# Adaptive modulation: products summed on GpSimd in the first mixers, the matrix in buffers of its own

## The chip, the cores and the metric

The kernel runs on one core of one Trainium2 chip, as one launch. The metric is the device time in microseconds (us). Before the change, three runs took 3637.04, 3640.06 and 3642.09 us; the median is 3640.06.

## What is computed

Two transformer blocks follow each other on 512 tokens of width 1024, in float32. Block one has two mixers (a gated linear attention, "gla", and sliding-window attention with sinks), a join of both through gates and two branch matrices, and a PEER layer: each token picks 128 of 16384 experts. Block two has other mixers and another PEER layer, and its norms are modulated by a vector that hangs on a conditioning vector `c` alone:

```python
c_act = jax.nn.silu(c)                       # c: (1, 1024)
mod = (c_act @ w_ada[l] + b_ada[l])[:, None, :]      # w_ada: (1, 1024, 6144), 25 MB
shift1, scale1, gate1, shift2, scale2, gate2 = jnp.split(mod, 6, axis=-1)
h = rms_norm(x, g_mix[l]) * (1.0 + scale1) + shift1
```

So `mod` needs nothing of block one, and is first needed at block two's first norm.

## The kernel before, in words

Tokens are in four blocks of 128. The activations of a norm are kept turned (features on partitions) in a high and a low part, `HTh` and `HTl`, and each weight matrix is brought in units of 128x2048 numbers (1 MB) through `ring`, a ring of R = 2 slots. ScalarE (`split_hi`, L267) writes a unit's high part, VectorE (`split_lo`, L275) its low part from the slot and the high part, and the slot is then free; TensorE does three products per pair (L292). The parts have two buffers. Each engine runs one fixed list of instructions in order; SyncE (SP) issues nearly all DMAs, in its own order, and waits in that order too. Eight PSUM banks are taken in turn by `bank`; a bank in `held` is passed over.

The list of stages is: norm 1; gla projections gl, gq, gk, gv (`gla_pe` and the like, from 28 us); the scan; sliding attention; the join (`join_pe`, `join_dve`: four units gb, four wb, four wo, 488 to 626 us); the norm before PEER one (p1n, `Norm`); its eight query units (641 to 730 us); then PEER one.

In PEER one, `peer_order` writes one order by hand for all engines. It lays 128 half units "up" (24 products over 384 tokens each, two to an expert unit) between VectorE's work of choosing experts ("pick"), of spreading the gates ("spread") and of dots with gathered expert rows for token block 0 ("dot", L1612). The same order serves PEER two, with the same code (class `Peer`, nq = 16 for one and 8 for two).

The modulation rides in PEER one: after each odd "up" of expert units 0 to 52, `mod_sp`, `mod_pe`, `mod_act` and `mod_dve` do their step n. `mod_fetch` brings 1024x128 numbers (512 KB) into one of two buffers in `scr`, and TensorE sums 8 products of 128x128 by 128x1 into one column of a held bank (`mod_pe`), 48 times. GpSimd has little to do in block one before PEER: three memsets, and `row_kept` (L1706), a copy of the norm's first row block that the norm's third row on VectorE waits for. In PEER it issues the gathers of expert rows (L1734). Their buffers `UR` are four in PEER one (one place is taken by the modulation) and five in PEER two.

Of the kernel before, what the change touches and what calls it, by code (L numbers as in the profile page):

```python
# [12 lines left out]
ALU = mybir.AluOpType  # L13
# [90 lines left out]
def build(nc, inp, out, at, gbuf, hbuf, xbuf, mod_d):  # L104
    with ExitStack() as ctx:
# [34 lines left out]
        dm_mw = [steps(f"ada_landed{i}") for i in range(3)]  # L140
# [310 lines left out]

        U = number

        def gla_sp(e, w):
            w.wait_ge(*at_point("turned", "n1", NB - 1))
            w.wait_ge(*at_point("ht", "n1"))
            s = steps("gla_small_landed")
            e.dma_start(WK[0:16, :], flat2("w_gk2")).then_inc(s.sem, s.up(by=16))
            e.dma_start(WK[16:17, :], inp["b_gk"]).then_inc(s.sem, s.up(("gla_gate_weights",), by=16))
            sp_row(e, "gla_norm_gain", gn, row("gla_norm_g"))  # L460
            for m in range(U["gl", 0], U["sqkv", 0]):
                load(e, w, m + R + 1)

        def gla_pool(e, w):
# [3 lines left out]
            e.memset(st, 0.0).then_inc(G.sem, G.up(("state_zero",)))  # L468
            w.wait_ge(*at_point("bt_done"))
            e.memset(LA, 0.0).then_inc(G.sem, G.up(("att_zero",)))  # L470

        def gla_pe(e, w):
# [3 lines left out]
            for name in ("gq", "gk"):  # L476
                for s in range(2):
# [3 lines left out]
                    cols_major(e, w, (name, s, 1), v, 128, ("used", m))  # L481
                if name == "gq":
# [5 lines left out]
            for s in range(4):  # L488
                m = U["gv", s]
                v = unit(w, m)  # L490
                for blk in range(NB):
                    rows_major(e, w, ("gv", s, blk), v, 256, blk, *([("used", m)] if blk == NB - 1 else []))
            w.wait_ge(*at_point("la", NB - 1))
            for h in range(4):
                ps = bank(w, ("bt", h))
                for blk in range(NB):
                    names = [("ps", ("bt", h)), ("bt_done",)] if blk == NB - 1 else []
                    matmuls(e, ps[:, blk * 128:(blk + 1) * 128], [(LA[:, blk, h * 128:(h + 1) * 128], c("u64"))], *names)
            for s in range(4):
# [38 lines left out]
        def gla_act(e, w):  # L538
# [26 lines left out]
            e.activation(A4, A4, ACT.Exp).then_inc(A.sem, A.up(("e4",)))  # L565
            for s in range(4):
# [19 lines left out]
        def gla_dve(e, w):  # L586
# [36 lines left out]
            for s in range(4):  # L623
                split_lo(e, w, U["gr", s] + 1)
            for blk in (1, 3):
# [309 lines left out]
        def sp_join(e, w):  # L935
            w.wait_ge(*at_point("pv_pe", NB - 1))
            sp_row(e, "ffn_gain", at_(14336, D), row("norm_ffn_g"))
            for m in range(U["gb", 0], U["wo", 0]):
                load(e, w, m + R + 1)
            w.wait_ge(*at_point("merged"))  # L940
# [3 lines left out]
            for m in range(U["wo", 0], U["p1q", 0]):  # L944
                load(e, w, m + R + 1)

        def join_pe(e, w):
            for s in range(4):
# [3 lines left out]
                cols_major(e, w, ("gb", s, 1), v, 128, ("used", m))  # L952
            w.wait_ge(*at_point("ob_low"))
# [64 lines left out]


        MO = 22528  # L1020
        mw = [at_(MO + 1024 * k, 1024).rearrange("p (c n) -> p c n", c=NC) for k in range(2)]
        bd, md = at_(MO + 3072, 48), at_(MO + 3136, 48)
        mrows = at_(MO + 3200, 128)
        ct = at_(26624, 8)
# [9 lines left out]
        def mod_sp(e, w, n):  # L1034

            if n == 0:
                w.wait_ge(*at_point("joined", NB - 1))
                sp_small(e, "c_landed", ct, inp["c_2"])
                sp_small(e, "ada_bias", bd, inp["b_ada_2"])
                mod_fetch(e, w, 0)  # L1040
            if n + 1 < MOD_STEPS:
                mod_fetch(e, w, n + 1)
            if n == MOD_STEPS + 4:
                w.wait_ge(*at_point("mod_rows"))
                sp_small(e, "mod", mod_d.rearrange("(s n) -> s n", n=128), mrows[0:48, :])

        def mod_act(e, w, n):
            if n == 0:
                w.wait_ge(*at_point("c_landed"))
                e.activation(ct, ct, ACT.Silu).then_inc(A.sem, A.up(("c_act",)))  # L1050
            if n == MOD_STEPS + 2:
                put_act(e, w, ("modt",), mrows[0:48, :], psum(("modt",))[0:48, 0:128], ("mod_rows",))

        def mod_pe(e, w, n):
            if n == 0:
                w.wait_ge(*at_point("c_act"))
                bank(w, ("mods",))
                held.add(bank_of["mods",])
            if n < MOD_STEPS:
                w.wait_ge(*at_point("ada", n))  # L1060
                names = [("ps", ("mods",))] if n == MOD_STEPS - 1 else []
                matmuls(e, psum(("mods",))[:, n:n + 1], [(mw[n % 2][:, cc, :], ct[:, cc:cc + 1]) for cc in range(NC)],
                        ("mod_used", n), *names)
            if n == MOD_STEPS:
                held.discard(bank_of["mods",])
            if n == MOD_STEPS + 2:
# [1413 lines left out]
```

## Time and profile before

| what | value |
|---|---|
| median of three runs | 3640.06 us |
| profiled execution, its own time | 3644.23 us |
| its span | 3642.4 us |
| TensorE busy | 3414.6 us, 94% |
| VectorE busy | 2608.9 us, 72% |
| ScalarE busy | 1408.1 us, 39% |
| GpSimd busy | 828.3 us, 23% |
| TensorE clock granted, mean | 0.966 of full |

Busy times overlap, and the shares are means over stages with different limits; what bounds a stage is read from its own rows. In the profile, PE is TensorE's matmul and PEld its weight load, DVE is VectorE, ACT ScalarE, POOL GpSimd, and SPq the queue of SyncE. A float32 product appears as two instructions, so 8 products are x16.

### The profile page before, as it was taken

What the parts mean: (1) busy time and instruction counts of PE and PEld (TensorE: products, weight loads), DVE (VectorE), ACT (ScalarE), POOL (GpSimd) and SP (SyncE); (2) the same over time, 40 slices, a digit from 0 to 9 for tenths busy, and PEclk for the clock granted to TensorE, in tenths of its full rate; (3) what the DMA queues carried; (4) which work ended last, traced back from release to release, by engine and by line L of the source; (5) the groups of instructions that cost most, each with busy time, mean ns of one, the idle gap of its engine ahead of it and who ended that gap; (6) DMA issues with size and microseconds to landing.
All of it is one profiled execution on the core that took longest, in us unless ns stands there. A gap on an engine that the chain in (4) does not pass through costs nothing.

```text
span 3642.4 us, 47375 instructions
## 1 busy us (share of the span) xinstructions
PE 3414.6 (94%) x19255; PEld 3022.9 (83%) x19255; DVE 2608.9 (72%) x4526; ACT 1408.1 (39%) x1892; POOL 828.3 (23%) x534
## 2 busy tenths in 40 slices
PE   6999998989999999999999889789998899999998
PEld 5968678889999998788887776779988898888887
DVE  3346544268878796788888487549898797788887
ACT  4324542232322475333333435433332476333333
POOL 0000000003333331233332000002454341233332
PEclk9999999999999999999999899889999999999999
DMA  3202123249989899899997120216888799899996
GB/s 128 82 25 80 48 87 110 81 159 330 322 284 325 277 348 332 328 349 364 357 360 275 53 70 6 89 59 232 290 299 275 272 345 337 338 363 364 353 365 236
DMA packets 373517, 855.62 MB, mean 235 GB/s; under 512 B 22513, under 2 KB 237345, under 8 KB 340146
## 3 DMA queue, kind: packets, MB, share of 16 engines
q1 hardware_dynamic: 299570, 584.12, 45.6%
q0 software_dynamic: 73728, 268.47, 20.4%
q8 instruction: 151, 2.47, 0.3%
q14 instruction: 68, 0.56, 0.0%
HBM read 746.58 MB, written 105.93 MB: 234 GB/s over the span
## 4 chain that ended last, share of the span: by engine, by line
PE 70%; DVE 21%; ACT 4%; DMA 3%; issue 1%; SPq 1%; POOL 0%; DVEq 0%; POOLq 0%; ACTq 0%
PE ps L292 39%; PE ps L1374 28%; DVE parts L275 5%; DVE scr L1612 4%; DVE scr L1650 2%; DVE scr L1645 2%; PE ps L314 1%; DMA scr<-in_p_rows_u,cst 1%; DVE scr L2169 1%; ACT parts L267 1%; DVE scr L2167 1%; DVE scr L1589 1%; DMA ring<-in_peer_u 1%; ACT scr L1441 1%; ACT scr L320 1%
## 5 line engine op out<-in xcount | busy, mean ns | idle before, releaser
L292 PE MATMUL ps<-ht_hi,parts 128*128 128x384 f32 (+1 forms) x5008 | 1386.1, 353 | 61.3 <-DVE parts L275 57.1
L292 PEld LDWEIGHTS ps<-ht_hi,parts 128*128 128x128 f32 x5008 | 935.5, 192 | 108.3 <-DVE parts L275 62.8
L275 DVE TENSOR_TENSOR parts<-ring,parts 128x2048 fp32r<-128x2048 f32 (+1 forms) x317 | 724.0, 2285 | 381.2 <-ACT parts L267 380.9
L267 ACT ACTIVATE parts<-ring 128x2048 fp32r<-128x2048 f32 (+1 forms) x317 | 606.3, 1913 | 840.9 <-PE ps L1374 676.1
L292 PE MATMUL ps<-ht_lo,parts 128*128 128x384 f32 (+1 forms) x2504 | 877.4, 350 | 0.0
L1734 POOL DMA_INDIRECT scr<-in_p_rows_u,cst x256 | 433.3, 1692 | 974.2 <-DVE scr L1612 642.5
L320 ACT ACTIVATE scr<-ps 128x384 f32<-128x384 f32 (+2 forms) x497 | 244.2, 504 | 1037.0 <-PE ps L292 976.0
L1734 POOL DMA_INDIRECT scr<-in_peer_v,cst x256 | 375.4, 1467 | 766.4 <-DVE xres L1629 619.3
L1374 PE MATMUL ps<-parts,ht_lo 128*128 128x512 f32 x2304 | 529.1, 390 | 6.8 <-DVE ht_lo L1698 6.8
L1374 PE MATMUL ps<-parts,ht_hi 128*128 128x512 f32 x2304 | 529.3, 390 | 4.5 <-DVE ht_hi L1698 4.5
L1374 PEld LDWEIGHTS ps<-parts,ht_lo 128*128 128x128 f32 x2304 | 433.8, 188 | 97.1 <-DVE ht_lo L1698 7.3
L1374 PEld LDWEIGHTS ps<-parts,ht_hi 128*128 128x128 f32 x2304 | 433.8, 188 | 94.9 <-DVE ht_hi L1698 5.1
L292 PEld LDWEIGHTS ps<-ht_lo,parts 128*128 128x128 f32 x2504 | 482.1, 193 | 18.2 <-issue 0.2
L292 PE MATMUL ps<-scr 128*128 128x128 f16 (+8 forms) x3040 | 337.1, 267 | 46.6 <-DVE scr L1650 19.1
L292 PEld LDWEIGHTS ps<-scr 128*128 128x128 f16 (+3 forms) x3040 | 282.5, 148 | 100.1 <-issue 42.5
L1629 DVE SCALAR_TENSOR_TENSOR xres<-scr,cst,xres 128x1024 f32<-128x1024 f32 x255 | 327.5, 1284 | 27.4 <-DVE xres L1629 0.5
L292 PE MATMUL ps<-parts,ht_hi 128*128 128x256 f32 (+1 forms) x1792 | 330.3, 288 | 10.7 <-DVE parts L275 4.9
L1612 DVE SCALAR_TENSOR_TENSOR scr<-scr,xres 128x1024 f32<-128x1024 f32 x256 | 306.1, 1217 | 31.3 <-DMA scr<-in_p_rows_u,cst 31.3
L292 PEld LDWEIGHTS ps<-parts,ht_hi 128*128 128x128 f32 x1792 | 285.6, 196 | 12.6 <-DVE parts L275 5.1
L292 PE MATMUL ps<-parts,ht_lo 128*128 128x256 f32 (+1 forms) x896 | 257.0, 287 | 0.0
L1441 ACT ACTIVATE scr<-ps 128x512 f32<-128x512 f32 x192 | 195.1, 1160 | 27.1 <-PE ps L292 21.5
L1706 POOL COPY xres<-scr 128x1024 f32<-128x1024 f32 x2 | 4.0, 2025 | 848.1 <-DVE scr L399 486.5
(236 smaller groups left out, 2514.6 us busy)
## 6 DMA issues: line engine op xcount, KB each, us to landing
ring<-in_peer_u SPq DMA_DIRECT2D x128, 1024.0 KB, 8.5
ring<-in_peer_v SPq DMA_DIRECT2D x128, 1024.0 KB, 7.6
hbuf<-scr SPq DMA_DIRECT2D x128, 384.0 KB, 7.9
gbuf<-scr SPq DMA_DIRECT2D x96, 512.0 KB, 8.7
scr<-gbuf SPq DMA_DIRECT2D x64, 768.0 KB, 9.3
scr<-hbuf SPq DMA_DIRECT2D x64, 768.0 KB, 11.8
ring<-in_w_in SPq DMA_DIRECT2D x35, 1024.0 KB, 5.1
scr<-in_w_ada SPq DMA_DIRECT2D x48, 512.0 KB, 9.6
```

The source lines that it names most:

```text
L267: e.activation(halves(m)[0], slot_view(m)[:, 0:units[m][0]], ACT.Copy).then_inc(A.sem, A.up(("hi", m)))
L275: e.tensor_tensor(lo, slot_view(m)[:, 0:units[m][0]], hi.bitcast(F32), ALU.subtract).then_inc(V.sem, V.up(("lo", m), ("slot", m)))
L292: ins = e.matmul(ps, l, r, start=(i == 0), stop=(i == n - 1))
L314: ins = e.transpose(ps[:, j * 128:(j + 1) * 128], src, ident)
L320: e.activation(dst, src, func).then_inc(A.sem, A.up(("free", key), *names))
L1374: ins = e.matmul(PSt[:, b * 512:(b + 1) * 512], l, r, start=(u == 0 and k == 0), stop=(u == NU - 1 and k == 5), skip_group_check=True)
L1441: e.activation(self.GS[u % 2][:, :, t0:t0 + 4].rearrange("p i t -> p t i"), psum(key).rearrange("p (t i) -> p t i", t=4), ACT.Copy, scale= ...
L1612: e.scalar_tensor_tensor(out=ur, in0=ur, scalar=1.0, in1=X[:, 0, :], op0=ALU.mult, op1=ALU.mult, accum_out=self.HD[:, k:k + 1]).then_inc(V ...
L1629: ins = e.scalar_tensor_tensor(out=x0, in0=vr, scalar=wk, in1=x0, op0=ALU.mult, op1=ALU.add)
L1645: e.tensor_tensor(OH.rearrange("p r t (i d) -> p (r t) i d", d=2), bc(self.iota16.rearrange("p (i d) -> p i d", d=2).unsqueeze(1), [128, 1 ...
L1650: e.tensor_tensor(GO.rearrange("p x t (i d) -> p x t i d", d=2), bc(OH[:, 1:2, :, :].rearrange("p x t (i d) -> p x t i d", d=2), [128, 2, ...
L1734: e.indirect_dma_start(rows[k % len(rows)], None, table, bass.IndirectOffsetOnAxis(ap=self.EID[:, k:k + 1], axis=0)).then_inc(s.sem, s.up( ...
```

## The change

- `w_ada_2` is sent rearranged, as 24 units of 128x2048 (1 MB): unit s holds, on each partition p, the eight rows c*128+p and columns 256s to 256s+255.
- GpSimd does the sum over the eight row groups: `ada_pool` multiplies the unit by `silu(c)` (2048 wide, in place), adds its halves (1024, 512, 256 wide, each waiting for the one before) into one of four small buffers.
- TensorE only sums over partitions: `ada_pe` does two products of 128x128 by a column of ones per unit, into a held bank.
- Units 0 to 8 are done in gla (buffers: the residual's rows `Xt`), 9 to 23 in the join and the query units of PEER one (buffers: where the first mixer's turned output was). The places in TensorE's list are fixed: units 0 and 1 after gq unit 1, then one after each unit, unit 8 after the `bt` products; 9 and 10 after gb unit 1, then one after each unit to the third query unit.
- ScalarE's Silu of `c` moves ahead of gla; it waits for unit 8's sum before the first write of gr into `Xt`.
- SP issues `ada_load(s)` in its list after a ring load, and for s from the third of a part on waits for sum s-2.
- All mod steps leave PEER one's order, and `UR` has five buffers there too.

```diff
+        ADA = 24
+        ADA_PARTS = [(0, 9), (9, ADA)]
+        ada_in = [[Xt[:, 2048 * k:2048 * k + 2048] for k in range(2)], [at_(22016 + 2048 * k, 2048) for k in range(2)]]
+        ada_acc = [[at_(o + 256 * k, 256) for k in range(4)] for o in (24976, 15360)]
...
+        def ada_load(e, w, s):
+            a = ADA_PARTS[ada_part(s)][0]
+            k = (s - a) % 2
+            if s - a >= 2:
+                w.wait_ge(*at_point("ada_sum", s - 2))
+            e.dma_start(ada_in[ada_part(s)][k], inp["w_ada_2"][s]).then_inc(dm_mw[k].sem, dm_mw[k].up(("ada", s), by=16))
+
+        def ada_pool(e, w, s):
+            part = ada_part(s)
+            a = ADA_PARTS[part][0]
+            x = ada_in[part][(s - a) % 2]
+            w.wait_ge(*at_point("c_act"))
+            w.wait_ge(*at_point("ada", s))
+            e.tensor_tensor(cview(x, 256), cview(x, 256), bc(ct.unsqueeze(2), [128, NC, 256]), ALU.mult).then_inc(G.sem, G.up())
+            for n in (1024, 512):
+                w.wait_ge(*G.now())
+                e.tensor_tensor(x[:, 0:n], x[:, 0:n], x[:, n:2 * n], ALU.add).then_inc(G.sem, G.up())
+            w.wait_ge(*G.now())
+            if s - a >= 4:
+                w.wait_ge(*at_point("ada_read", s - 4))
+            e.tensor_tensor(ada_acc[part][(s - a) % 4], x[:, 0:256], x[:, 256:512], ALU.add).then_inc(
+                G.sem, G.up(("ada_sum", s)))
+
+        def ada_pe(e, w, s):
...
+            w.wait_ge(*at_point("ada_sum", s))
+            acc = ada_acc[part][(s - a) % 4]
+            e.matmul(psum(key)[:, 2 * s:2 * s + 1], acc[:, 0:128], one, start=True, stop=True)
...
+            e.matmul(psum(key)[:, 2 * s + 1:2 * s + 2], acc[:, 128:256], one, start=True, stop=True).then_inc(
+                P.sem, P.up(("ada_read", s), *names))
...
         def gla_sp(e, w):
...
+            sp_small(e, "ada_bias", bd, inp["b_ada_2"])
+            ada_load(e, w, 0)
+            ada_load(e, w, 1)
             for m in range(U["gl", 0], U["sqkv", 0]):
                 load(e, w, m + R + 1)
+                if U["gq", 0] <= m < U["gv", 3]:
+                    ada_load(e, w, 2 + m - U["gq", 0])
...
+                    for i in {("gq", 1): (0, 1), ("gk", 0): (2,), ("gk", 1): (3,)}.get((name, s), ()):
+                        ada_pe(e, w, i)
...
+            w.wait_ge(*at_point("ada_sum", ADA_PARTS[0][1] - 1))
             for s in range(4):
                 split_hi(e, w, U["gr", s] + 1)
...
         def sp_join(e, w):
             w.wait_ge(*at_point("pv_pe", NB - 1))
             sp_row(e, "ffn_gain", at_(14336, D), row("norm_ffn_g"))
+            ada_load(e, w, 9)
+            ada_load(e, w, 10)
             for m in range(U["gb", 0], U["wo", 0]):
                 load(e, w, m + R + 1)
+                ada_load(e, w, 11 + m - U["gb", 0])
...
             for m in range(U["wo", 0], U["p1q", 0]):
                 load(e, w, m + R + 1)
+                ada_load(e, w, 11 + m - U["gb", 0])
+            ada_load(e, w, 23)
...
+                for i in ((), (9, 10), (11,), (12,))[s]:
+                    ada_pe(e, w, i)
...
+                ada_pe(e, w, 13 + s)
...
+                ada_pe(e, w, 17 + s)
...
-        MOD_STEPS = 48
-
-        def mod_fetch(e, w, s):
-            k = s % 2
-            if s >= 2:
-                w.wait_ge(*at_point("mod_used", s - 2))
-            e.dma_start(mw[k], inp["w_ada_2"].rearrange("o (c p) n -> p (o c) n", p=128)[:, :, 128 * s:128 * s + 128]).then_inc(
-                dm_mw[k].sem, dm_mw[k].up(("ada", s), by=16))
...
-                matmuls(e, psum(("mods",))[:, n:n + 1], [(mw[n % 2][:, cc, :], ct[:, cc:cc + 1]) for cc in range(NC)],
-                        ("mod_used", n), *names)
...
-                self.UR = [at_(x, D) for x in (8192, 9216, 21504, 24576, 25600)[0:4 if nq == 16 else 5]]
+                self.UR = [at_(x, D) for x in (8192, 9216, 21504, 24576, 25600)]
...
             def pool(self, e, w):
                 tag = self.tag
+                if self.nq == 16:
+                    for s in range(9, 22):
+                        ada_pool(e, w, s)
                 w.wait_ge(*at_point("row", self.norm.tag, 0))
                 w.wait_ge(*self.pt("x_saved"))
                 e.tensor_copy(X[:, 0, :], self.norm.hb[0]).then_inc(G.sem, G.up(("row_kept", self.norm.tag)))
+                if self.nq == 16:
+                    for s in range(22, ADA):
+                        ada_pool(e, w, s)
+                    w.wait_ge(*at_point("mod"))
```

## Rows read from the trace of the kernel before

**Rows 1.** Chain of waits, 740 to 1300 us: start, us, what.
```profile
755.63 6.40 DMA scr<-in_w_ada
762.17 181.94 PE ps L292 x1128
1088.30 10.64 DMA scr<-in_w_ada
```

**Rows 2.** Timeline of TensorE near 796 us: start, us, engine, line, operation.
```profile
796.47 1.84 PE L292 MATMUL ps<-scr 128*128 128x1 f32 x16
798.17 0.42 PE L292 MATMUL ps<-ht_hi,parts 128*128 128x384 f32 x1
```

**Rows 3.** Stretches: PEER one, PEER two: us, busy of five engines, clock, DMA share, GB/s.
```profile
745.00:1458.50 713.50, 681.70 (x4620) 673.79 (x4618) 561.87 (x1287) 293.42 (x321) 213.99 (x133) 0.97 0.89 304
2451.00:3106.00 655.00, 604.32 (x3851) 591.72 (x3849) 559.98 (x1285) 290.59 (x318) 228.63 (x133) 0.96 0.84 289
```

**Rows 4.** Groups of TensorE in those stretches: busy, mean ns, idle before, releaser.
```profile
L292 PE MATMUL ps<-ht_hi,parts 128*128 128x384 f32 x2048 | 548.6, 343 | 10.8 <-DVE parts L275 10.8
...
L292 PE MATMUL ps<-ht_hi,parts 128*128 128x384 f32 x2048 | 547.1, 344 | 37.7 <-DVE parts L275 37.7
```

**Rows 5.** Groups of GpSimd, whole run.
```profile
L1729 POOL TENSOR_TENSOR xres<-xres,scr 128x512 f32<-128x512 f32 x6 | 7.7, 1286 | 18.1 <-DVE scr L1680 17.8
L470 POOL MEMSET scr<- 128x2048 f32 x1 | 1.8, 1812 | 112.8 <-PE ps L292 112.8
L468 POOL MEMSET scr<- 128x1024 f32 x1 | 0.9, 946 | 0.0
```

**Rows 6.** Timelines of GpSimd and VectorE, 2373 to 2379 us.
```profile
2376.52 2.02 POOL L1706 COPY xres<-scr 128x1024 f32<-128x1024 f32 x1 [361.61 <-DVE scr L404]
...
2375.23 1.22 DVE L404 TENSOR_TENSOR scr<-scr 128x1024 f32<-128x1024 f32 x1
2376.37 1.28 DVE L399 SCALAR_TENSOR_TENSOR scr<-xres,scr 128x1024 f32<-128x1024 f32 x1
2377.68 1.94 DVE L404 TENSOR_TENSOR scr<-scr 128x1024 f32<-128x1024 f32 x1
```

**Rows 7.** Timelines of GpSimd and VectorE, end of the run.
```profile
3622.76 8.05 POOL L1729 TENSOR_TENSOR xres<-xres,scr 128x512 f32<-128x512 f32 x6 [17.79 <-DVE scr L1680]
...
3624.70 0.69 DVE L1680 TENSOR_TENSOR scr<-ps,scr 128x512 f32<-128x512 f32 x1 [0.67 <-PE ps L1374]
```

**Rows 8.** Timelines in gla: SPq, VectorE, TensorE.
```profile
28.74 0.36 SPq L425 DMA_DIRECT2D scr<-in_gla_norm_g  x1
...
35.72 2.29 DVE L275 TENSOR_TENSOR parts<-ring,parts 128x2048 fp32r<-128x2048 f32 x1 [1.26 <-ACT parts L267]
...
55.36 3.70 PE L292 MATMUL ps<-scr 17*128 17x512 f32 x8
...
78.66 0.79 PE L292 MATMUL ps<-ht_hi,parts 128*128 128x512 f32 x1 [8.48 <-DVE parts L275]
158.64 0.80 PE L292 MATMUL ps<-parts,ht_hi 128*128 128x256 f32 x2 [4.93 <-DVE parts L275]
```

**Rows 9.** Groups of VectorE, 493 to 641 us.
```profile
L275 DVE TENSOR_TENSOR parts<-ring,parts 128x2048 fp32r<-128x2048 f32 x12 | 27.5, 2293 | 40.0 <-ACT parts L267 40.0
L1008 DVE TENSOR_TENSOR ht_lo<-scr,ht_hi 128x512 fp32r<-128x512 f32 x8 | 5.5, 692 | 5.6 <-ACT ht_hi L985 5.6
```

**Rows 10.** Timelines in the join and after: SPq, VectorE.
```profile
487.83 0.34 SPq L425 DMA_DIRECT2D scr<-in_norm_ffn_g  x1
...
614.28 0.42 DVE L1016 TENSOR_TENSOR xres<-xres,ps 128x256 f32<-128x256 f32 x1 [2.46 <-PE ps L292]
...
625.80 0.42 DVE L1016 TENSOR_TENSOR xres<-xres,ps 128x256 f32<-128x256 f32 x1 [2.45 <-PE ps L292]
...
633.83 1.28 DVE L399 SCALAR_TENSOR_TENSOR scr<-xres,scr 128x1024 f32<-128x1024 f32 x1
```

**Rows 11.** DMA issues of the page: count, KB each, us to landing.
```profile
ring<-in_w_in SPq DMA_DIRECT2D x35, 1024.0 KB, 5.1
```

More of the change, by code:

```diff
@@ L139, in build @@
         dm_hl = [steps(f"h_landed{i}") for i in range(2)]
-        dm_mw = [steps(f"ada_landed{i}") for i in range(3)]
+        dm_mw = [steps(f"ada_landed{i}") for i in range(2)]
         dm_rows = [steps(f"rows_landed{i}") for i in range(5)]
@@ new lines, in ada_pe @@
+        def ada_pe(e, w, s):
+            part = ada_part(s)
+            a, b = ADA_PARTS[part]
+            key = ("mods", part)
+            if s == a:
+                bank(w, key)
+                held.add(bank_of[key])
+            w.wait_ge(*at_point("ada_sum", s))
+            acc = ada_acc[part][(s - a) % 4]
+            e.matmul(psum(key)[:, 2 * s:2 * s + 1], acc[:, 0:128], one, start=True, stop=True)
+            names = [("ps", key)] if s == b - 1 else []
+            e.matmul(psum(key)[:, 2 * s + 1:2 * s + 2], acc[:, 128:256], one, start=True, stop=True).then_inc(
+                P.sem, P.up(("ada_read", s), *names))
+            if s == b - 1:
+                held.discard(bank_of[key])
@@ new lines, in ada_dve, with ada_turn @@
+        def ada_dve(e, w, part):
+            a, b = ADA_PARTS[part]
+            key = ("mods", part)
+            cols = slice(2 * a, 2 * b)
+            w.wait_ge(*at_point("ps", key))
+            w.wait_ge(*at_point("ada_bias"))
+            e.tensor_tensor(md[:, cols], psum(key)[:, cols], bd[:, cols], ALU.add).then_inc(
+                V.sem, V.up(("free", key), ("mod_done", part)))
+        def ada_turn(e, w):
+            for part in range(2):
+                w.wait_ge(*at_point("mod_done", part))
+            ps = bank(w, ("modt",))
+            e.transpose(ps[0:48, 0:128], md, ident).then_inc(P.sem, P.up(("ps", ("modt",))))
@@ L468, in gla_pool @@
             e.memset(st, 0.0).then_inc(G.sem, G.up(("state_zero",)))
+            for s in range(*ADA_PARTS[0]):
+                ada_pool(e, w, s)
             w.wait_ge(*at_point("bt_done"))
@@ L624, in gla_dve @@
                 split_lo(e, w, U["gr", s] + 1)
+                if s == 0:
+                    ada_dve(e, w, 0)
             for blk in (1, 3):
@@ L1214, in sp @@
                     load(e, w, m + R + 1)
+                if self.nq == 16:
+                    w.wait_ge(*at_point("mod_rows"))
+                    sp_small(e, "mod", mod_d.rearrange("(s n) -> s n", n=128), mrows[0:48, :])
                 if self.nq == 8:
@@ L1300, in pe @@
                     cols_major(e, w, (tag, "qp", 2 * s + 1), v, 128, ("used", m))
+                    if nq == 16 and s < 3:
+                        ada_pe(e, w, 21 + s)
+                    if nq == 16 and s == 6:
+                        ada_turn(e, w)
                 w.wait_ge(*self.pt("qp_out", 0))
@@ L1468, in dve @@
                             psum((tag, "qp", 2 * s + 1)).rearrange("p (b t) -> p b t", b=NB), (tag, "qp_out", 1))
+                    if nq == 16 and s == 2:
+                        ada_dve(e, w, 1)
                 if nq == 16:
@@ L2356, in act_program @@
             norm1.act(e, w)
+            w.wait_ge(*at_point("c_landed"))
+            e.activation(ct, ct, ACT.Silu).then_inc(A.sem, A.up(("c_act",)))
             gla_act(e, w)
```

67 lines of the change are left out of this document (15 added, 52 removed).

## The prediction

> **What bounds the kernel now.** I read the page first: TensorE is busy 94% of the span, and the chain of waits runs mostly through its products. Then the chain in the stretch that holds the modulation: TensorE is on it for 182 us without a break, and twice the chain goes through the landing of `w_ada`, 6.4 and 10.6 us [rows 1]. The timeline prices one modulation step: 16 instructions from 796.47, and the next "up" product at 798.17 [rows 2], so 1.70 us, 0.11 us an instruction, of TensorE's time. Last, the same order of work stands twice in the trace, with the modulation in PEER one and without it in PEER two. From first "up" to first "down" they take 713.5 and 655.0 us, with nearly the same clock (0.97 and 0.96) and nearly the same VectorE work (561.9 and 560.0 us) [rows 3]. In PEER one TensorE waits for VectorE's low parts 10.8 us, in PEER two 37.7 us [rows 4]: with the steps out, part of their time comes back as waiting for VectorE.
>
> **What leaves PEER one.** By TensorE's own time 48 x 1.70 = 82 us go, and the waits for `w_ada` in the chain, 17 us. I don't take this 99 us but the pair in the trace, 713.5 - 655.0 = 58.5 us, since PEER two is what PEER one becomes: same order, five buffers for rows. One thing differs. In PEER one the last key unit keeps its ring slot until the scores are done, so VectorE begins its first split late; I take 2 us for it (0 to 4, the low end if the later slack takes it up). Gain: 56.5 us. Bounds: 50 (VectorE the bound more often) and 99.
>
> **The new work on GpSimd.** A step is four two-input operations over 2048, 1024, 512 and 256 numbers. The trace has the 512 one: 1.286 us [rows 5]. The memsets give the fixed part, (1.812 - 0.946)/1024 = 0.85 ns a number and so 0.08 us fixed [rows 5]. Then 2.36 ns a number, and 4.90 + 2.49 + 1.29 + 0.68 = 9.4 us a step, waits between the four taken as hidden in the recorded lengths. Bounds: 8.9 with a fixed part of 0.2 us, and 12 if the multiplication with its spread operand or the waits cost 0.6 us an operation more. The Trainium skill (GPSIMD Engine Reference, 3.1) has measured 4.50 us for a 2048-wide `tensor_tensor` on GpSimd; by it the step would be 8.9 us and the sum below 6 us better.
>
> **What the two engines take from each other.** One meeting of the two decides this [rows 6]. GpSimd's copy, ready at 2376.52, took 2.02 us, VectorE's two-input operation had begun at 2376.37 and ended at 2377.65; less the wait until then it is 0.89 us for 1024 numbers. VectorE's next, issued at 2377.68, took 1.94 instead of 1.22 us: by its length it worked from 2378.40, and the copy ended at 2378.54. So a VectorE operation with both inputs in SBUF and a GpSimd operation that reads SBUF run one after the other, in both directions. An operation of VectorE with one input in PSUM kept its 0.69 us beside GpSimd's sums [rows 7]. The rest counts the first kind as exclusive, the second as free. In the new kernel the first kind are the splits (L275, 2.29 us), L1006 and L1008 (0.69 us, eight each) [rows 9], and the norm's L399.
>
> **TensorE's new work.** Four instructions a unit at 0.11 us are 0.45 us, 24 times, in earlier stages.
>
> **gla.** The first two loads leave behind the gain's DMA (28.74 us [rows 8]) and the bias, at 29.5, and land 5.1 us later [rows 11], at 34.6. Two sums are 18.8 us and meet two splits (35.72 and the next unit's), 4.6 us: the second sum ends at 58.0. TensorE asks for it at 55.36, ahead of the products that feed ScalarE's log chain, which ends in TensorE's 8.48 us wait at 78.66 [rows 8]. So the chain moves by 2.6 us and two units' products, 0.9. From there a unit of the matrix follows each unit of weights (11.5 us like a wo unit [rows 10], + 0.45), and GpSimd with one split needs 11.7, so it keeps up; five more times 0.45 us = 2.3; the third unit's products lie in the 8.48 us and the last's in the 4.93 us wait at 158.64. Queued behind TensorE's wait is the log chain, behind SP's waits for sums are ring loads, needed some 15 us after their turn, and behind GpSimd's sums the memset of `LA`, needed only at the scan. A split that meets the multiplication is up to 4.9 us late; the low part lies ready 4 to 6 us ahead, so nothing is taken. ScalarE's Silu with a table load is about 1.5 us ahead of a split whose result lies ready 2 us. gla: +6 us (3 to 12).
>
> **The join.** The first load is issued at 488.2, behind 487.83 [rows 10], and lands at 493.3. From there GpSimd is never out of work: two buffers, a landing of 5.1 us under a sum of 9.4. TensorE ends each unit by asking for the sum, so it goes at the sums' pace while that is slower. The tenth sum (unit 18, asked for after wo 0) ends at 493.3 + 10 x 9.4 + nine splits 20.6 + sixteen operations of L1006 and L1008 11.0 = 618.9 us. The last three wo units are TensorE's own again: 625.80 - 614.28 = 11.5 us each [rows 10], + 0.45, 35.9 in all. TensorE ends at 654.8; now its last result is read at 625.80. That is +29 us. SP waits for sums ahead of ring loads, which keep a unit's slack. Then the norm: its third row (633.83 now [rows 10]) waits for `row_kept`, and behind this copy stands the multiplication of unit 22, 4.9 us, in front of VectorE's row; the last row meets the next sum in part. I take 5.5 us (1 to 8); nothing else is under way there. Three query units more, 1.4 us. Join: +36 us (9 to 50). The store and turn of `mod` at the last query unit lie long ahead of block two.
>
> **The sum.** -56.5 + 6 + 36 = -14.5 us. The profiled execution of 3644.2 us becomes 3629.7; it stood 4.2 us above the median of 3640.06, so the forecast is 3625.5 us.
>
> **The rivals.** *The exclusion does not hold for sums against splits*, only for copies. Then sum 10 is asked for 2.5 us too early, the rest keeps up: join 2.5 + 15 x 0.45 = 9, gla 3.5, together 3640 - 56.5 + 12.5 = 3596 us. For it: the trace has no two-input sum beside a split; against: the copy shows it in both directions [rows 6].
> *VectorE's chain stretches too.* In wb VectorE's own unit is 7.8 us: a split, and twice L1003, L1006, ScalarE's 0.70 (the idle time of 5.6 us over eight) and L1008, 0.69 each [rows 9]; with a full GpSimd step between its operations it is 17.2 us, against 9.4 + 5.05 = 14.5 counted above. Four units: +11 us, 3636 us. For it: the chain is serial and each of its two-input operations can find GpSimd ahead; against: GpSimd's long operation can run beside L1003 and ScalarE's part.
> *The other side: the GpSimd step is dearer than the row of 512 says.* It decides in the join, where ten steps pace TensorE, and at the first wait in gla, two more: 14.5/12 = 1.2 us, so from a step of 10.6 us the kernel is slower. At 12 us it costs 12 x 2.6 = 31 us: 3657 us. For it: no row has a 2048-wide operation, a spread operand or a chain of four with waits; against: copy and memsets scale evenly.
> *PEER one gains all of TensorE's time*, 99 us: 3583 us. Against it: the 37.7 us of waiting [rows 4], and VectorE busy 560 of 655 us.
>
> **How the numbers follow.** Forecast 50%, own range 3612 to 3639; no exclusion 15%; stretched chain 15%; dearer step 14%; the full gain 6%. What a measurement can tell from no change is 0.2%, 7.3 us. Faster by more: nearly all of the forecast's 50, the 15 and the 6, less 3 near the bound, 68%. Within: most of the stretched chain, 17%. Slower: the dearer step and a rest of the stretched chain, 15%. Range 3596 to 3646: the dearest steps and the full gain are left out.
>
> **What would show it.** In the new profile: GpSimd's 2048-wide operation near 4.9 us alone and longer beside splits; L275's mean over 2.3 us in gla and the join; TensorE waiting for GpSimd at 55 and after gb 1, and units of 12 to 14.5 us in gb and wb, 12 at the end of wo; the third row of p1n's norm near 633.8 + 6 + 29 + 5 = 674 us; PEER one's stretch 655 to 660 us, with 35 to 40 us of waiting for L275. It is wrong if GpSimd keeps up without lengthening L275 (then near 3596), or if PEER one's stretch stays over 670 us.

## The result, and the profile after

After the change the kernel takes 3635.94 us (median of 20 runs, 3626.78 to 3640.61), beside 3644.11 us for the kernel before (20 runs, 3636.94 to 3649.09): a ratio of 0.9976, 95% interval 0.9969 to 0.9983. By this ratio it is 8.7 us faster (the two medians stand 8.2 us apart), where 14.5 were forecast. The profiled execution takes 3638.6 us with a span of 3636.8; before it was 3644.2 and 3642.4. The granted clock is 0.961 of full speed (before 0.966).

The page of the changed kernel, its parts 1 and 4:

```profile
PE 3352.8 (92%) x18583; PEld 2953.1 (81%) x18583; DVE 2650.4 (73%) x4527; ACT 1408.8 (39%) x1891; POOL 1060.8 (29%) x630
...
PE 58%; DVE 31%; ACT 4%; DMA 4%; POOL 1%; issue 1%; SPq 1%; DVEq 0%; POOLq 0%; ACTq 0%
```

TensorE has less to do, and VectorE has a larger part in the chain of waits. GpSimd, which has all the new work, has 1% of the chain: keep that line in mind, since it turns out that most of the new work's price is paid through GpSimd all the same.

Five marks that stand in both traces cut the span, and the difference of each piece can be set beside a step of the prediction:

| piece, by marks on TensorE | before | after | difference | forecast |
|---|---|---|---|---|
| start to the first product of gla | 27.9 | 28.9 | +1.0 | in the 6 below |
| to the last transposes of gla's output (480.69, 495.29) | 452.8 | 466.4 | +13.6 | +6 |
| to the first query product, past the join and its norm (640.93, 683.60) | 160.2 | 188.3 | +28.1 | +29 and +5.5 |
| query and key units, to PEER one's first "up" (744.89, 791.32) | 104.0 | 107.7 | +3.8 | +1.4 |
| first "up" to first "down" of PEER one (1458.60, 1449.42) | 713.7 | 658.1 | -55.6 | -56.5 |
| the rest, to the span's end | 2183.8 | 2187.4 | +3.6 | 0 |

The sum is -5.5 us, the difference of the two spans. The last line holds no changed work; in ten other profiled executions, of the kernels below that are alike behind that mark, the same piece took from 2180.5 to 2186.7 us, so its 3.6 us say little. PEER one came out as its twin in the same trace had said [rows 3], and so did what it waits for [rows 4]. These are the stretch (columns: from and to, us; busy us and instructions of TensorE, its weight load, VectorE, ScalarE, GpSimd; clock, DMA share, GB/s) and TensorE's largest group in it:

```profile
791.30:1449.40 658.10, 602.55 (x3852) 588.57 (x3850) 560.05 (x1286) 291.32 (x318) 223.61 (x133) 0.97 0.86 291
```

```profile
L292 PE MATMUL ps<-ht_hi,parts 128*128 128x384 f32 x2048 | 545.3, 343 | 42.4 <-DVE parts L275 42.4
```

The wait for VectorE's low parts, 10.8 us before, is 42.4 now; the second PEER layer had shown 37.7. So the deviation lies ahead of PEER one, in gla and the join.

**gla.** The piece grew by 13.6 us, 11.4 of them in one place. TensorE's timeline (start, length, line, operation, and in brackets the idle time with its releaser):

```profile
145.76 0.36 PE L499 MATMUL ps<-cst,scr 128*128 128x1 f32 x2
162.40 0.77 PE L292 MATMUL ps<-parts,ht_hi 128*128 128x256 f32 x2 [16.28 <-DVE scr L510]
```

Behind its four small instructions of one sum, TensorE stands still for 16.28 us; before, it waited 4.93 us at this place [rows 8]. The releaser, L510, is the VectorE operation that reads the modulation's bank. VectorE's timeline shows why it comes so late:

```profile
146.54 2.29 DVE L691 TENSOR_TENSOR scr<-scr 128x2048 f32<-128x2048 f32 x1
...
157.68 2.28 DVE L702 TENSOR_TENSOR scr<-scr 128x2048 f32<-128x2048 f32 x1
159.88 2.28 DVE L275 TENSOR_TENSOR parts<-ring,parts 128x2048 fp32r<-128x2048 f32 x1
162.09 0.17 DVE L510 TENSOR_TENSOR scr<-ps,scr 128x18 f32<-128x18 f32 x1
```

It takes 0.17 us, but is written behind six operations of the scan and a split, 2.29 us each. The modulation has its columns in one PSUM bank until then. The bank is the next in turn, and the first product of the gr units asks for it. The clock has a small part in it. These are two stretches behind the wait (columns as above):

```profile
160.00:165.00 5.00, 2.60 (x12) 2.63 (x13) 2.25 (x2) 0.00 (x0) 0.00 (x0) 0.50 0.31 81
165.00:170.00 5.00, 5.00 (x35) 5.00 (x35) 0.00 (x0) 0.38 (x1) 0.00 (x0) 0.76 0.39 132
```

The granted clock is 0.50, its lower level of 1.2 GHz, and then 0.76 on average, where before it was 0.71 and 1.00.

**The join.** TensorE waits for GpSimd once, and TensorE's other long waits name VectorE (engine, line, what it waited for: us in all, times, longest; 503 to 684 us):

```profile
PE ps L292 <- DVE ht_lo L1099: 10.8, 1, 10.8
PE ps L314 <- DVE scr L399: 10.5, 3, 4.7
PE ps L497 <- POOL scr L485: 6.9, 1, 6.9
```

The first stands ahead of the wo units, where it was 2.90 us before; the second is the norm. VectorE's groups from 493 to 690 us (count, busy us, mean ns, idle before) are to be read beside [rows 9]:

```profile
L275 DVE TENSOR_TENSOR parts<-ring,parts 128x2048 fp32r<-128x2048 f32 x13 | 44.6, 3433 | 47.5 <-ACT parts L267 47.5
L1099 DVE TENSOR_TENSOR ht_lo<-scr,ht_hi 128x512 fp32r<-128x512 f32 x8 | 15.2, 1905 | 5.6 <-ACT ht_hi L1076 5.6
L1097 DVE TENSOR_TENSOR scr<-xres,scr 128x512 f32<-128x512 f32 x8 | 13.5, 1683 | 0.3
L1094 DVE TENSOR_TENSOR scr<-ps,scr 128x512 f32<-128x512 f32 x8 | 5.4, 680 | 0.0
```

The split takes 3433 ns instead of 2293, L1099, which was L1008, 1905 instead of 692, and L1097, which was L1006, 1683 instead of 692. L1094 has an input in PSUM and kept its 680 ns. GpSimd's sums are lengthened as well. Its timeline has a free step and one beside splits:

```profile
56.38 3.60 POOL L478 TENSOR_TENSOR xres<-xres,scr 128x2048 f32<-128x2048 f32 x1
60.06 3.72 POOL L481 TENSOR_TENSOR xres<-xres 128x1024 f32<-128x1024 f32 x2
63.86 0.73 POOL L485 TENSOR_TENSOR scr<-xres 128x256 f32<-128x256 f32 x1
...
558.24 3.60 POOL L478 TENSOR_TENSOR scr<-scr 128x2048 f32<-128x2048 f32 x1
561.92 6.03 POOL L481 TENSOR_TENSOR scr<-scr 128x1024 f32<-128x1024 f32 x2
```

From 56.38 to 64.55 a step takes 8.2 us, not 9.4. The two adds, 1024 and 512 wide, stand in one line: 3.72 us free, 6.03 us beside VectorE's work.

Nor is GpSimd always at work in the join: from 569 us on it waits four times for the matrix itself, 3.81, 6.50, 8.55 and 3.88 us. These are the longest of these waits, and SyncE's longest of the same stretch (503 to 670 us):

```profile
629.48 3.60 POOL L478 TENSOR_TENSOR scr<-scr 128x2048 f32<-128x2048 f32 x1 [8.55 <-DMA scr<-in_w_ada]
```

```profile
SPq L258 <- DVE parts L275: 66.5, 7, 16.6
```

A load of the matrix stands in SyncE's list behind a ring load, and the ring load waits for VectorE's split to free its slot. So a late VectorE can make the next unit of the matrix late as well.

### The profile page after: what moved, and what is told of

Read it like the earlier page. It is cut to its first block, busy times and chain, and to the rows that moved or that the text cites. A ratio compares the mean times of both kernels' runs of the same rounds, so it can differ in the third digit from the quotient of the medians.

```text
span 3636.8 us, 46117 instructions
## 1 busy us (share of the span) xinstructions
PE 3352.8 (92%) x18583; PEld 2953.1 (81%) x18583; DVE 2650.4 (73%) x4527; ACT 1408.8 (39%) x1891; POOL 1060.8 (29%) x630
## 3 DMA queue, kind: packets, MB, share of 16 engines
q8 instruction: 146, 2.39, 0.3%
## 4 chain that ended last, share of the span: by engine, by line
PE 58%; DVE 31%; ACT 4%; DMA 4%; POOL 1%; issue 1%; SPq 1%; DVEq 0%; POOLq 0%; ACTq 0%
PE ps L1407 28%; PE ps L292 27%; DVE parts L275 7%; DVE scr L1645 6%; DVE scr L1683 2%; DVE scr L1678 2%; DMA scr<-in_p_rows_u,cst 2%; DVE scr L1622 1%; ACT parts L267 1%; PE ps L314 1%; DVE scr L1626 1%; DVE scr L1620 1%; DVE scr L1624 1%; DMA ring<-in_peer_u 1%; DVE scr L2209 1%
## 5 line engine op out<-in xcount | busy, mean ns | idle before, releaser
L275 DVE TENSOR_TENSOR parts<-ring,parts 128x2048 fp32r<-128x2048 f32 (+1 forms) x317 | 745.9, 2355 | 373.3 <-ACT parts L267 373.2
L1662 DVE SCALAR_TENSOR_TENSOR xres<-scr,cst,xres 128x1024 f32<-128x1024 f32 x255 | 327.5, 1284 | 28.1 <-DVE xres L1662 0.9
L1645 DVE SCALAR_TENSOR_TENSOR scr<-scr,xres 128x1024 f32<-128x1024 f32 x256 | 305.8, 1217 | 27.9 <-DMA scr<-in_p_rows_u,cst 27.8
L292 PE MATMUL ps<-scr 128*128 128x128 f16 (+7 forms) x2272 | 247.5, 273 | 38.7 <-DVE scr L1683 21.8
L292 PEld LDWEIGHTS ps<-scr 128*128 128x128 f16 (+3 forms) x2272 | 188.5, 132 | 92.5 <-issue 34.0
L324 DVE COPY scr<-ps 128x256 f32<-128x256 f32 (+2 forms) x74 | 37.6, 522 | 201.7 <-PE ps L292 167.1
## 6 DMA issues: line engine op xcount, KB each, us to landing
scr<-hbuf SPq DMA_DIRECT2D x64, 768.0 KB, 11.6
```

What stands on the lines that cost most here:

```text
L275: e.tensor_tensor(lo, slot_view(m)[:, 0:units[m][0]], hi.bitcast(F32), ALU.subtract).then_inc(V.sem, V.up(("lo", m), ("slot", m)))
L292: ins = e.matmul(ps, l, r, start=(i == 0), stop=(i == n - 1))
L324: e.tensor_copy(dst, src).then_inc(V.sem, V.up(("free", key), *names))
L1645: e.scalar_tensor_tensor(out=ur, in0=ur, scalar=1.0, in1=X[:, 0, :], op0=ALU.mult, op1=ALU.mult, accum_out=self.HD[:, k:k + 1]).then_inc(V ...
L1662: ins = e.scalar_tensor_tensor(out=x0, in0=vr, scalar=wk, in1=x0, op0=ALU.mult, op1=ALU.add)
```

## The experiments

All times are medians beside runs of the kernel before on the same chip. Where kernels are compared with each other, it is by their ratios, times 3644 us. The line numbers shift by a few where lines were added.

**The bank in gla.** The first experiment moves the reader of the modulation's bank ahead of the scan's six operations and changes nothing else.

```
             put_dve(...)                # of bt
+            ada_dve(e, w, 0)
...
-                if s == 0:              # behind the split of gr unit 1
-                    ada_dve(e, w, 0)
```

> The changed kernel with one instruction of VectorE moved: the addition that empties the first part's PSUM bank stands right behind the copies of bt, not behind the split of the second gr unit. Theory (the bank): in the changed kernel TensorE stood 16.3 us until 162.4 us, because the next bank in turn was the modulation's, and its reader stood behind six operations of 2.29 us on VectorE. With the reader in front TensorE does gr unit 0 (11.5 us) in that time and waits only for the split of gr unit 1, near 162 us. So 11.5 us less than the changed kernel: 20 us under the kernel before, ratio near 0.9945, and the gl-to-join stretch ends 11 us earlier. Rival (the stall was VectorE's chain in any case): TensorE waits the same time somewhere else before the scan, the ratio stays near 0.9976.

It took 3621.66 us beside 3643.38, a ratio of 0.9938 (0.9925 to 0.9952): 22.6 us faster than before by the ratio, 13.9 better than the change alone. TensorE's timeline:

```profile
148.71 0.48 PE L292 MATMUL ps<-parts,ht_hi 128*128 128x256 f32 x2 [0.62 <-DVE scr L510]
...
164.29 0.51 PE L292 MATMUL ps<-parts,ht_hi 128*128 128x256 f32 x2 [3.84 <-DVE parts L275]
```

The wait of 16.28 us is 0.62, and the products that feed VectorE's scan now run under it. The last transposes of gla stand at 480.53 us, beside 480.69 in the kernel before: with the bank free in time, the new work in gla costs nothing that one execution can show. The mark itself varies: in e8 below, whose gla is that of the kernel before, it stands at 482.80 us. The join is as it was (waits of 10.8, 10.5 and 6.4 us). Every further experiment but e8 carries this move.

**What the sums cost.** e2 keeps every wait and semaphore, but each GpSimd operation is 16 numbers wide and the last is a memset, so the modulation is left out. e3 puts memsets of the same whole length in place of the sums, which also leaves the modulation out: GpSimd is as busy, but reads nothing.

```
-  e.tensor_tensor(cview(x, 256), cview(x, 256), bc(ct.unsqueeze(2), ...), ALU.mult)
+  e.tensor_tensor(x[:, 0:16], x[:, 0:16], x[:, 16:32], ALU.mult)      # e2, and the adds likewise
+  e.memset(x[:, 0:2048], 1.0); w.wait_ge(*G.now()); e.memset(x[:, 0:2048], 1.0)   # e3, and so on
```

> As e1, but GpSimd's four sums are 16 numbers wide, and the last is a memset of the small buffer, so the modulation itself is left out; all loads, waits, TensorE products and the order stay. It shows what GpSimd's sums cost in all. Theory (GpSimd's time and its exclusion against VectorE): the join to the end of p1n's norm, 188 us in the changed kernel against 160 before, falls to 160 plus 12 units x 0.45 = 166 us, the splits are back at 2.29 us, and the whole is 44 us under the kernel before (ratio 0.988). Rival (the second stream of loads and SP's waits slow the weights): the splits still start late and the join stays over 175 us, ratio near 0.992.

> As e1, but each sum of GpSimd is replaced by memsets of nearly the same total length (3.6, 2.3, 1.3, 0.8 us a step), which read nothing, so the modulation is left out. It parts GpSimd's time from its exclusion against VectorE. If only GpSimd's time counts (TensorE waits for sums): as e1, near 0.9945. If the exclusion counts: splits at 2.29 us, no lengthened operation in wb, the wait before wo back from 10.8 to 3 us and the norm 4 us shorter; only TensorE's wait for unit 10's sum (about 3 us, since the steps no longer wait for splits) stays. Then 15 us under e1, ratio near 0.990.

e2 took 3596.11 us, ratio 0.9864 (0.9848 to 0.9881); e3 3604.81, ratio 0.9891 (0.9875 to 0.9907). In the trace of e3, VectorE's groups from 490 to 655 us and TensorE's waits:

```profile
L1103 DVE TENSOR_TENSOR ht_lo<-scr,ht_hi 128x512 fp32r<-128x512 f32 x8 | 5.5, 692 | 5.6 <-ACT ht_hi L1080 5.6
```

```profile
PE ps L314 <- DVE scr L399: 5.8, 3, 4.5
PE ps L502 <- POOL scr L491: 3.2, 1, 3.2
PE ps L292 <- DVE ht_lo L1103: 2.6, 1, 2.6
```

Beside a GpSimd that only writes, VectorE's operation has its 692 ns again, and the split its 2293. The Trainium skill (SBUF — State Buffer, "Who interferes with whom") says that a VectorE instruction with two SBUF inputs contends with a GpSimd instruction that reads SBUF, not with one that only writes. The traces agree: 692 ns beside memsets, 1905 beside sums. So the sums cost e1 27 us (ratios 0.9938 - 0.9864 = 0.0074). Of this 0.0047, 17 us, is the reading, by which VectorE and GpSimd shut each other out: a step of e3 keeps its 8.4 us beside splits, so GpSimd's own lengthening is in the 17 too. The other 0.0027, 10 us, is GpSimd's time as such; the intervals of e2 and e3 touch, so this part is the less certain. The first query product shows it by place: 646.36 us in e2, 653.91 in e3, 670.76 in e1. The join with its norm, 160.2 us in the kernel before, takes 167.7 us in e2, 174.1 in e3 and 190.2 in e1.

**Shorter operations.** If VectorE has to wait until the GpSimd operation under way ends, shorter ones should cost it less. e5 does all of the modulation, in pieces of 512.

```
-  e.tensor_tensor(cview(x, 256), cview(x, 256), bc(...), ALU.mult)
+  for c0 in range(0, NC, 2):                      # four of 512, each waits for the last
+      e.tensor_tensor(xs, xs, bc(ct[:, c0:c0 + 2]...), ALU.mult)
...
+                for o in range(0, n, 512):        # the add of 1024: two of 512
```

> As e1, complete, but the 2048-wide multiplication is cut in four of 512 and the 1024-wide addition in two of 512. Theory (a VectorE operation that meets GpSimd waits for the one operation under way): the longest wait of a split falls from 3.6 to about 1.3 us and the norm's third row comes 2.5 us earlier; 4 us under e1, ratio near 0.9935. Rival (VectorE and GpSimd take turns, so more operations mean no less waiting, and each cut costs GpSimd 0.1 to 0.2 us): GpSimd's step grows from 8.2 to 9 us, TensorE waits longer for unit 10, and the time is that of e1 or 3 us over it.

3611.81 us, ratio 0.9911 (0.9894 to 0.9929): 10 us better than e1, and 32 better than before. The same kernel run again later:

> e5 again, unchanged, beside e10 and e11 on the same chip: both theories say 0.991 as in its first run, and the differences of e10 and e11 are taken to this one.

It took 3614.28 us, ratio 0.9910 (0.9896 to 0.9924). VectorE's groups and TensorE's waits of e5, 490 to 663 us:

```profile
L275 DVE TENSOR_TENSOR parts<-ring,parts 128x2048 fp32r<-128x2048 f32 x15 | 39.3, 2620 | 54.1 <-ACT parts L267 54.0
L1104 DVE TENSOR_TENSOR ht_lo<-scr,ht_hi 128x512 fp32r<-128x512 f32 x8 | 7.5, 932 | 5.6 <-ACT ht_hi L1081 5.6
```

```profile
PE ps L314 <- DVE scr L399: 9.2, 3, 4.5
PE ps L503 <- POOL scr L491: 8.5, 1, 8.5
PE ps L292 <- DVE ht_lo L1104: 2.7, 1, 2.7
```

The split is 2620 ns and L1104 932; the wait ahead of wo is back at 2.7 us. The price is that a step is longer, 9.2 us free (two of them follow at 57.96 and 67.20), so the one wait for GpSimd is 8.5 us instead of 6.4. e9 goes on to pieces of 256, fifteen operations a step, with TensorE asking for the sums as late as in e6 below.

```
-            for c0 in range(0, NC, 2):
+            for c0 in range(0, NC):
...
-                for o in range(0, n, 512):
+                for o in range(0, n, 256):
```

> As e6, complete, with every sum of GpSimd cut to 256 numbers: 15 operations a step in place of 7. If the longest single operation is what VectorE pays, its splits fall further (from 1.3 to 0.7 us of waiting at most) and it is 2 us under e6, near 0.989. If each operation's fixed part counts, GpSimd's step grows to 10 us or more, GpSimd paces the gb units, and it is 3 to 10 us over e6, 0.990 to 0.993. I expect the second.

3648.16 us, ratio 1.0005 (0.9995 to 1.0014): the gain is gone. The eight multiplications of two steps in a row in GpSimd's timeline, and one place of TensorE's:

```profile
61.64 5.44 POOL L482 TENSOR_TENSOR xres<-xres,scr 128x256 f32<-128x256 f32 x8
...
72.67 5.46 POOL L482 TENSOR_TENSOR xres<-xres,scr 128x256 f32<-128x256 f32 x8
```

```profile
562.08 0.59 PE L503 MATMUL ps<-cst,scr 128*128 128x1 f32 x2 [12.32 <-POOL scr L491]
```

From 61.64 to 72.67, a free step takes 11.0 us. The kernel takes 32 us more than e6, where at most 10 were expected. TensorE now waits for sums in many places: 5.6 and 6.7 us in gla, and 22.5 us in the join, where e6 waits 8.2. Late in the join a step, beside VectorE's work, takes 13.1 us (644.03 to 657.09), more than TensorE needs for a unit of weights and its products for a sum (11.5 and 0.45 us). The longest single wait, 14.54 us, is in the norm, for VectorE's third row, and this row waits for GpSimd's copy of the first:

```profile
691.25 1.56 DVE L399 SCALAR_TENSOR_TENSOR scr<-xres,scr 128x1024 f32<-128x1024 f32 x1 [13.28 <-POOL xres L1747]
```

```profile
690.11 1.03 POOL L1747 COPY xres<-scr 128x1024 f32<-128x1024 f32 x1 [7.20 <-DMA xbuf<-xres]
```

The copy waits for a store, `x_saved`. SyncE issues it at 619.02 us in the kernel before, 11.6 us ahead of the copy. In the new list it stands behind the load of unit 23, which waits for the sum of unit 21; in e9 it leaves at 683.31.

An operation of 256 numbers takes 0.68 us in its chain (5.44/8), 0.13 us more than half of one of 512 (4.39/4 = 1.10). With 4, 7 and 15 operations a free step takes 8.2, 9.2 and 11.0 us.

**Asking later.** e6 and e11 keep the pieces of 512 and let TensorE ask for a sum later. e10 takes GpSimd off the norm: ahead of unit 22 it waits until the norm's turned rows are written.

```
-                for i in ((), (9, 10), (11,), (12,))[s]:
+                for i in ((), (), (9, 10), (11, 12))[s]:      # e6
+                for i in ((), (), (9,), (10, 11))[s]:         # e11, and one unit later from there on
...
+                    w.wait_ge(*at_point("ht", self.norm.tag)) # e10, e11, on GpSimd ahead of unit 22
```

> As e5 (short sums, bank freed early), complete, with TensorE's first asks in the join moved one unit on: units 9 and 10 after gb unit 2, 11 and 12 after gb unit 3. Theory: the 8.5 us in which e5's TensorE waits at 520 us for unit 10's sum and the half clock behind it go, since GpSimd has ended unit 10 by about 521 us and the new ask comes at 523 us; units 11 and 12 are asked for at 534 us, when GpSimd, 9 us a step, is near 539: 5 us come back there. 4 to 8 us under e5, ratio near 0.9895. Rival (GpSimd paces the join whatever the place of the ask): what is saved at gb 2 is waited for in full at gb 3 and after; the time is e5's, 0.991.

> As e5, complete, with one wait more: GpSimd begins the sums of units 22 and 23 when p1n's norm is turned, not behind the copy of its first row. In e5 VectorE's third and fourth norm rows meet these sums, and TensorE waits 3.3 and 1.5 us for them, against 1.0 and 1.3 before. Theory (they meet in the norm): the norm from its first transpose to the first query product falls from 13.4 to 10.5 us; 3 us under e5, ratio near 0.990; the sums are still in time for the second and third query unit. Rival (the half clock after p1n's waits decides, or the sums come late now): no change, 0.991.

> As e10, complete, with every ask in the join one unit further behind its load: unit 9 after gb unit 2, 10 and 11 after gb 3, 12 to 15 after wb 0 to 3, 16, 17, then 18 and 19, then 20 after the wo units. In e5 TensorE waited 8.5 us at gb 1, in e6 8.2 us at gb 3: moving only the first asks moved the wait. Theory (GpSimd's first sums in the join are one unit late and its pace is otherwise kept): no wait for a sum of over 1 us in the join, 8 us of waiting and some 3 us of half clock less; 8 us under e10, ratio near 0.988. Rival (VectorE's wb chain, lengthened by GpSimd, ends the join at the same time whatever TensorE does before): TensorE waits longer before wo in place of it, 0 to 3 us under e10, 0.9895.

| kernel | us | ratio, interval | first query product |
|---|---|---|---|
| e5 | 3611.81 | 0.9911 (0.9894 to 0.9929) | 662.19 |
| e6 | 3615.27 | 0.9917 (0.9903 to 0.9930) | 663.47 |
| e10 | 3611.39 | 0.9900 (0.9884 to 0.9916) | 660.86 |
| e11 | 3609.51 | 0.9898 (0.9885 to 0.9912) | 663.43 |

TensorE's waits at the modulation's instructions in e5 and e6, and those of e11's join by cause:

```profile
520.38 0.59 PE L503 MATMUL ps<-cst,scr 128*128 128x1 f32 x2 [8.51 <-POOL scr L491]
```

```profile
543.55 0.59 PE L503 MATMUL ps<-cst,scr 128*128 128x1 f32 x2 [8.19 <-POOL scr L491]
```

```profile
PE ps L314 <- DVE scr L399: 9.9, 3, 4.8
PE ps L503 <- POOL scr L491: 7.7, 3, 6.1
PE ps L292 <- DVE ht_lo L1105: 1.4, 1, 1.4
```

The wait moves with the question (520, 543, 630 us) and hardly shrinks: 8.5, 8.2, and 7.7 us in three parts, of which 6.1 at 630. In e5 and e11 GpSimd has no break from the landing of the first load of the join (497.4 and 499.9 us) to the end of unit 21's sum, 148 us for 13 steps: 11.4 us a step beside VectorE, where a free one takes 9.2. So it is not a badly placed question but the sum of GpSimd's steps against the units of weights, as the rival of e6 had it. e11 was expected to have no wait for a sum over 1 us; it has one of 6.1.

e10's waiting in the norm fell from 3.29 and 1.45 to 2.97 and 1.09 us, and the piece from the norm's first transposes (648.7 us) to the query product from 13.4 to 12.2 us, where 10.5 was expected. What is left is not GpSimd's sums, as none runs there: the third row still waits 1.98 us for the copy behind the late store, in e11 3.73 us. A kernel with the store ahead of the last loads was not tried.

The last column is of one execution each; the last mark of gla, in the same code, stands between 479.96 and 484.89 us in the four. By time the four can't be told apart; they are 0.8 to 1.0% faster than the kernel before.

**What PEER one gained from.** e8 is the kernel before, with one of the eight small products of each modulation step; seven eighths of the modulation are left out. e7 is e5 with four buffers for expert rows in PEER one instead of five.

```
-  matmuls(e, psum(("mods",))[:, n:n + 1], [(...) for cc in range(NC)], ...)
+  matmuls(e, psum(("mods",))[:, n:n + 1], [(...) for cc in range(1)], ...)        # e8, from before
...
-                self.UR = [at_(x, D) for x in (8192, 9216, 21504, 24576, 25600)]
+                self.UR = [at_(x, D) for x in (8192, 9216, 21504, 24576, 25600)[0:4 if nq == 16 else 5]]  # e7
```

> The kernel before with one of the eight products of each modulation step: seven eighths of the sum are left out, all 48 loads, waits and the order stay. 672 instructions less at 0.106 us are 71 us of TensorE's time. Theory (VectorE takes a good part of TensorE's gain back, as in PEER two): the stretch from the first up to the first down goes from 713.7 to 668 us, ratio near 0.9875, and TensorE's wait for low parts rises from 10.8 to over 30 us. Rival (the waits for w_ada and the steps' places cost, not the products): the stretch stays over 690 us, ratio over 0.993.

> As e5, complete, but PEER one has four buffers for gathered rows, as the kernel before had. It parts the fifth buffer from the removed modulation steps in PEER one. Theory (the gain is TensorE's time): VectorE waits some 6 us more for rows in the stretch (18.7 us in the kernel before against 12.6 in PEER two), part of it hidden; 0 to 4 us over e5, ratio 0.991 to 0.992. Rival (the fifth buffer carries much of the gain): 10 us or more over e5, 0.994.

e8 took 3613.57 us, ratio 0.9906 (0.9890 to 0.9922), PEER one's stretch 679.7 us (747.02 to 1426.76). e7 took 3625.20 us, ratio 0.9948 (0.9932 to 0.9964), the stretch 667.4 beside 659.5 us in e5. TensorE's waits in e8's stretch, then VectorE's group that reads the rows, of e7 and of e5:

```profile
PE ps L292 <- DVE parts L275: 26.4, 9, 7.4
PE ps L292 <- DMA scr<-in_w_ada: 21.7, 9, 8.8
PE ps L292 <- DVE scr L1650: 10.2, 12, 4.1
```

```profile
L1650 DVE SCALAR_TENSOR_TENSOR scr<-scr,xres 128x1024 f32<-128x1024 f32 x128 | 153.1, 1217 | 20.6 <-DMA scr<-in_p_rows_u,cst 20.5
```

```profile
L1650 DVE SCALAR_TENSOR_TENSOR scr<-scr,xres 128x1024 f32<-128x1024 f32 x128 | 153.0, 1217 | 13.2 <-DMA scr<-in_p_rows_u,cst 13.1
```

Seven eighths of the products alone, 48 x 14 instructions, are worth 34.0 us of the stretch (713.7 to 679.7), and the wait for VectorE's low parts is then 26.4 us: what TensorE no longer does comes back in part as waiting, as the forecast had it. The size lies between the two that were expected of e8, 668 us and over 690. From there to e7's 667.4 the last product, the loads and their 21.7 us of waiting go; the fifth row buffer brings the last 7.9 us of the stretch. By the ratios it is 13 us, as its rival had it (0.994), with intervals that allow 8 as well. The fifth buffer was in the pair of the prediction, but not named in it as a gain with a size.

## Why the prediction was right or wrong

**PEER one**, -56.5 us forecast, -55.6 measured, and 35 to 40 us of waiting for L275, 42.4 measured. Taking the pair of PEER layers in the trace, instead of TensorE's own 99 us, was right. The rival of the full gain is out: it would need a TensorE that doesn't wait. The 2 us taken off for a late first split were not tested.

**gla**, +6 us forecast (3 to 12), +14.6 measured (the first two pieces of the table). The step that failed reads "the third unit's products lie in the 8.48 us and the last's in the 4.93 us wait at 158.64". The first half held: that wait is 6.55 us now, at 80.45. The second did not. The prediction counted TensorE's instructions and GpSimd's steps there, but not what the modulation holds while its result lies unread: a PSUM bank whose reader stands on VectorE behind 13.7 us of scan and a split. e1 shows the term: 13.9 us by time, 14.8 at the mark. The 2.6 us at the first wait, 0.9 and 2.3 us of units that the forecast counted in gla did not show either: with sums of 2048 TensorE never waits for GpSimd there, what it does more is taken from its other waits (13.4 us for low parts before, 8.8 in e1), and with e1's move the mark is 0.16 us ahead of the kernel before.

**GpSimd's step**, 9.4 us forecast, 8.2 measured. The 512 and 256 wide adds fit (1.28 and 0.73 us for 1.29 and 0.68), as does the 1024 wide (2.39 for 2.49). The multiplication of 2048 with its spread operand, bounded only from the dear side, was the cheap one: 3.60 us for 4.90. The rival of a dearer step is out.

**The join's 29 us.** The number is close: join and norm together +28.1 for 34.5. The mechanism was half right. The forecast had TensorE paced by the sums up to unit 18, asked for after wo 0. In the trace it waits for GpSimd once, 6.92 us at 531.64. Most arrives through VectorE, by the exclusion that [rows 6] had shown: splits of 3433 ns, L1097 and L1099 of 1683 and 1905, and so the wait of 10.8 us ahead of wo. This is the mechanism of the rival "VectorE's chain stretches too", which stood beside the forecast at 15% as an addition of 11 us; it came true, but in place of the pacing, not on top. That the step was 1.2 us shorter fits this, but no run shows it apart. The step "GpSimd is never out of work" failed as well: it waits four times for its loads, 22.7 us in all, which stand in SyncE's list behind ring loads that wait for VectorE's splits. e1, e2 and e3 show the parts of the join and its norm: of 30.0 us in e1, 7.5 stay with sums of no length (TensorE's instructions and the rest), 6.4 more come with GpSimd's time and 16.1 with the reading. The first rival, no exclusion of sums against splits, is out by the 3433 ns.

**The norm**, +5.5 us forecast: the third row starts at 672.31 (forecast 674) and takes 4.55 us instead of 1.28, beside a multiplication of unit 22 that began 0.13 us earlier, as described; the last row took 2.18. TensorE's waits for the norm's rows grew by 3.4 us (7.1 to 10.5).

```profile
672.31 4.55 DVE L399 SCALAR_TENSOR_TENSOR scr<-xres,scr 128x1024 f32<-128x1024 f32 x1 [0.42 <-PE ps L314]
```

```profile
672.18 3.59 POOL L478 TENSOR_TENSOR scr<-scr 128x2048 f32<-128x2048 f32 x1
```

**The query units**, +1.4 us forecast, +3.8 measured. TensorE has one new wait here, 0.6 us for L510. The rest of the 2.4 us lies largely in the granted clock, which the forecast left out: in the first 10 us of the piece it is 0.70, where it was 0.84 before. In e1 it is 0.70 as well and the piece takes 107.7 us; in e2 and e3, whose norms have shorter waits, it is 1.00 and the piece takes 104.9.

Against the forecast of -14.5 us, then: gla +8.6, join and norm -6.4, query units +2.4, PEER one +0.9, and 3.6 us in work that did not change, 9.1 in all, which gives the profiled pair's -5.5. The twenty runs of each, at -8.7 by their ratio, are 3 us better than this pair, within what one execution differs from the next. So the total is nearer than its terms: gla came out 8.6 us dearer and the join with its norm 6.4 us cheaper than forecast, and these cancel in part, by luck. The one term that was missed and is shown by an experiment is the bank in gla; without it the change would have brought 22.6 us, more than forecast.

## What to carry to other kernels

When work is moved, list not only its instructions and waits but what it holds until its result is read: a PSUM bank in rotation stops the next that asks for it, whatever the held result is worth; an operation of 0.17 us written 16 us too late cost 13.9 us here. Two-input work given to GpSimd is paid by VectorE's two-input operations: look for the longest GpSimd operation beside them and cut it, but only until the longer chain of GpSimd becomes the bound (2048 wide 0.9938, 512 wide 0.9911, 256 wide 1.0005). Look in the DMA queue's list too: whatever stands behind a load that waits for the new work is as late as that work, here the store that the norm hangs on. And where the same order of work stands in a trace with and without the moved part, its difference is worth more than a sum of instruction times (55.6 us measured, 56.5 by the pair, where TensorE's own time and its waits for the matrix said 99).

## What the runs showed of the hardware

A GpSimd multiplication of 2048 numbers with a spread second operand takes 3.60 us, 1.76 ns a number; an add of 1024 with two full operands takes 2.39 us, 2.34 ns a number. Whether the spread or the operation makes the difference was not tried: in e5 the multiplications of 512 take 1.10 us and the adds of 512 1.28, the same order at one width. The price of a link in a GpSimd chain that waits for its own last result is small but not nothing: 11 more operations a step are 2.8 us, 0.25 us each. And the exclusion of two-input work holds for VectorE's splits into rounded parts as for plain subtractions: 2293 ns became 3433 beside operations of up to 3.6 us, and 2620 beside operations of 1.1 to 1.3.
